# A load of attention values moved to a later place in a DMA queue, in a hybrid encoder block on one core

## The chip, the cores and the metric

The kernel runs on one core of one Trainium2 chip. The metric is the time of one execution on the device, in microseconds (us); lower is better.

## The reference, cut to what matters

One encoder layer over 1024 tokens of width 1024: RMSNorm, one input projection, then two groups of heads that read the same input, one output projection with a residual add, a gated FFN with a short convolution, a last RMSNorm. Group A is a bidirectional scan (RWKV-7), group B a windowed attention with distance penalties and a learned sink. The change lies in the loop in which both groups are computed together.

```python
def step(S, inp):                      # group A, 1024 tokens, two directions z
    rt, wt, kt, vt, at, bt = inp
    Sa = jnp.einsum('zbhij,zbhj->zbhi', S, at)
    S = S * wt[..., None, :] + Sa[..., :, None] * bt[..., None, :] + vt[..., :, None] * kt[..., None, :]
    return S, jnp.einsum('zbhij,zbhj->zbhi', S, rt)
...
    s = jnp.einsum('bnqhgd,bnkhd->bnhgqk', qb, kb).astype(f32) * (D ** -0.5)     # group B
    s = s - slopes[:, :, None, None] * dist.astype(f32)
    s = jnp.where(valid[None, :, None, None], s, MASK_VALUE)
    p = jax.nn.softmax(jnp.concatenate([s, sink_col], axis=-1), axis=-1)[..., :-1]
    o = jnp.einsum('bnhgqk,bnkhd->bnqhgd', p.astype(v.dtype), vb)
```

`vb` is a band of three blocks of 128 rows of the values: a query block needs the block before it, its own, and the one after it.

## The kernel before

Each engine has one program, and semaphores tie them together. The scan is computed in chunks of 32 tokens, 32 of them for each direction; four chunks make one pass, so there are eight passes (i = 0 to 7), and each pass has four steps (q = 0 to 3). Every step works on one chunk of each direction. In the same pass the scores of query block i are computed (heads group g = 0 in steps 0 and 1, g = 1 in steps 2 and 3), and the probabilities and the value product of block i - 1 are finished.

**TensorE (`chunk_steps`).** A step issues, in this order: the products with the chunk's own values (L912) and with the state S (L921); scores (L863) in even steps or transposes of probabilities (L873) in odd ones; the products with the inverses (L944); in odd steps, the transposes of a third part and the first third of the value product, `values(i - 1, g, (0,), ...)` (L889); then the state's update (L959) and the output (L968); in odd steps last the other two thirds of the value product (L889). The engine takes its instructions in order. So what waits at L889 in step 1 holds back L959 of the same step, and with it the state. `values(i - 1, ...)` waits ahead of its first third for the values of block i - 1:

```python
                        pe.wait_ge(val_full, 16 * i + 16)
```

**VectorE.** In each step it copies results to SBUF (L1928, L1936), adds to the state and scales it (L1947, L1950, behind L959), and works on the softmax. In passes 5 to 7 it also centres, in steps 1 and 2, two tiles of the scan's output (`y_centre`, L1898 to L1904) that SyncE has read back from DRAM (`y_d`). In step 1 that follows L1947, L1950 and the three small `maxima` operations.

**ScalarE** copies the other half of the results, computes the exponentials and copies the scan's output to `Ys` (L1347, semaphore `Y_out`).

**SyncE** is the queue of nearly all DMAs of this loop. It runs through a list in order and stops at each wait. In pass i it issues, for slot 0: the store of output 0 (`store_y`, four DMAs, L516), that of output 1, then `load_scan(i + 1, 0)`; for slot 1: queries and keys of the next pass (`load_qk`, L470), the store of output 2, the distances (L474), the store of output 3, the values of block i (`load_values(i)`, L477, 192 KB, into the one buffer `vs`), and `load_scan(i + 1, 1)`. A `load_scan` is ten DMAs: two of 768 KB (L455), four of the inverses (L460), four of `v_d` (L463). At the end of passes 4 to 6 it also reads back two tiles of `y_d` (`load_y`, L528, two DMAs of 512 KB). What `load_scan(i + 1, 1)` brings is read from step 2 of pass i + 1 on. Ahead of `load_values(i)` stands a wait for `o_mm`, which says that TensorE has finished the value product of block i - 1 and `vs` is free. Pass 7 is written out behind the loop; its values go to a buffer of their own, `vs_last`.

**GpSimd** reads the input x again into SBUF, eight DMAs of 512 KB, once the output of pass 1 is computed (L1596).

Of the kernel before, what the change touches and what calls it, by code (L numbers as in the profile page):

```python
# [40 lines left out]
NC = T // C  # L41
# [12 lines left out]
FREE = 1  # L54
# [25 lines left out]
def hymba_block(nc, a):  # L80
    with ExitStack() as ctx:
# [3 lines left out]
        def sem(name):  # L85
            return ctx.enter_context(nc.semaphore(name))
# [222 lines left out]
        s = {n: sem(n) for n in names}  # L309
# [73 lines left out]
        def _(sp):  # L383
# [40 lines left out]
            for j in range(NPAIR):  # L424
                last = j == NPAIR - 1
# [23 lines left out]
            def load_scan(i, slot, given=True, inverses=True):  # L449

                for z in range(2):
                    c = (4 * i + 2 * slot) if z == 0 else (i * -4 + (NC - 2 - 2 * slot))
                    both = (2 * i + slot) if z == 0 else (i * -2 + (NC // 2 - 1 - slot))
                    if given:
                        sp.dma_start(AGB[slot][:, z].rearrange("p m j n -> p (m j n)"),  # L455
                                     scan_d[z, bass.ds(both, 1)].rearrange("o p m j n -> (o p) (m j n)"))\
                          .then_inc(scan_full[slot], 16)
                    for e in range(2):
                        if inverses:
                            sp.dma_start(TIs[slot][64 * e:64 * e + C, z], TI_d[z, e][:, bass.ds(c, 2)])\  # L460
                              .then_inc(scan_full[slot], 16)
                        if given:
                            sp.dma_start(UV[slot][64 * e + C:64 * e + 2 * C, z].rearrange("p c j i -> p c (j i)"),  # L463
                                         v_rows[e][:, bass.ds(c, 2), :]).then_inc(scan_full[slot], 16)

            def load_qk(n):

                for dst, src in ((qs, q_d.rearrange("j p t -> p j t")[:, :, bass.ds(n * P, P)]),
                                 (ks, kk_d.rearrange("g p t -> p g t")[:, :, bass.ds(n * P, BAND)])):
                    sp.dma_start(dst, src).then_inc(qk_full, 16)  # L470

            def load_distances(n):

                sp.dma_start(nd, a["negdist"][bass.ds(n, 1)].rearrange("o p n -> (o p) n")).then_inc(nd_full, 16)  # L474

            def load_values(n, dst=vs, full=val_full):
                sp.dma_start(dst, va_d.rearrange("(b p) n -> p b n", p=P)[:, bass.ds(n, 3), :]).then_inc(full, 16)  # L477
# [32 lines left out]
            def store_y(i, q):  # L510

                sp.wait_ge(s["Y_out"], 4 * i + q + 1 + FREE)
                for z in range(2):
                    c = 4 * i + q if z == 0 else i * -4 + (NC - 1 - q)
                    for e in range(2):
                        sp.dma_start(y_rows[z, bass.ds(c, 1), e].rearrange("o t n -> (o t) n"),  # L516
                                     Ys[q % 2][64 * e + C:64 * e + 2 * C, z])\
                          .then_inc(ys_stored[q % 2], 16)

            def load_y(r, tiles_):  # L520

                for slot, n in enumerate(tiles_):
                    sp.wait_ge(ys_stored[slot], 128 * r + 128 * YT + FREE)
                sp.sem_inc(passed, 1)
                for slot, n in enumerate(tiles_):
                    sp.wait_ge(yin_used[slot], r + FREE)
                    sp.sem_inc(passed, 1)
                    sp.dma_start(yin[slot], y_d[:, bass.ds(n * P, P)].rearrange("z p n -> p z n"))\  # L528
                      .then_inc(y_full[slot], 16)

            for first, last in ((0, 1), (1, YT - 1), (YT - 1, NC // 4 - 1)):
                with sp.Fori(first, last) as i:
                    for slot in range(2):
                        if slot == 1:
                            sp.wait_ge(s["sc_mm"], 8 * i + 8)
                            load_qk(i + 1)
                        store_y(i, 2 * slot)
                        if slot == 1:
                            sp.wait_ge(s["sc_out"], 8 * i + 8)
                            load_distances(i + 1)  # L540
                        store_y(i, 2 * slot + 1)
                        if slot == 1:
                            sp.wait_ge(s["o_mm"], 2 * i + FREE)
                            load_values(i)
                        sp.wait_ge(s["Y_mm"], 4 * i + 2 * slot + 2)
                        sp.wait_ge(s["S_mm"], 4 * i + 2 * slot + 2)
                        load_scan(i + 1, slot)
                    if first == YT - 1:
                        load_y(i - (YT - 1), (i * -1 + (NC // 4 - 1), i))
            def load_weights(slot, n, src, kn=KD):  # L550

                sp.wait_ge(wt["lo"][slot], n + SPLITS[slot] + FREE)
                sp.dma_start(w_raw[slot][:, 0:kn], src).then_inc(wt["full"][slot], 16)

            load_values(NC // 4 - 1, vs_last, last_full)
            for q in range(4):
                store_y(NC // 4 - 1, q)
# [62 lines left out]
            for gi in range(len(GROUPS)):  # L620
                for i in range(KD // 2):
                    for slot in range(2):
                        last = gi == len(GROUPS) - 1 and i == KD // 2 - 1
# [1648 lines left out]
```

## Time and profile before

| | |
|---|---|
| median of 3 runs | 1454.77 us (1452.99 to 1455.56) |
| the profiled execution | 1455.56 us, its span 1453.8 us |
| TensorE busy | 1321.5 us (91%) |
| VectorE busy | 869.3 us (60%) |
| ScalarE busy | 551.8 us (38%) |
| mean granted TensorE clock | 0.941 of full speed |
| DMA over the span | 179.52 MB, mean 123 GB/s |
| the eight passes of the loop | some 365 to 617 us from the start |

A row of the timeline gives start, duration, engine, line, operation, operands and count; in square brackets stands the idle time of the engine before it and what ended that. SPq is the DMA queue of SyncE. "Landing" is the time from the issue of a DMA to the moment its data are there. The granted clock is the share of TensorE's full clock.

### The profile page before, as it was taken

To read this page: it belongs to the slowest core of one execution; us is meant where nothing else is said; L and a number is where in the kernel's file an instruction comes from. 1 tells how busy PE (TensorE), PEld (TensorE's weight loads), DVE (VectorE), ACT (ScalarE), POOL (GpSimd) and SP (SyncE) were. 2 spreads that over 40 slices of the span, in tenths; PEclk is the share of its full clock that TensorE was granted. 3 is DMA by queue.
4 is the path that set the end of the run, shared out by engine and by line. 5 is a ranking of instruction groups with operands and counts; after the bars stand their busy time and mean duration, and the time that the engine had idled before them with its cause. 6 is when DMAs were issued, how large, how long until landed. Compare 5 with 4: busy or idle time off the path is not lost.

```text
span 1453.8 us, 28394 instructions
## 1 busy us (share of the span) xinstructions
PE 1321.5 (91%) x11292; PEld 1034.9 (71%) x11292; DVE 869.3 (60%) x1071; ACT 551.8 (38%) x760; POOL 169.2 (12%) x165
## 2 busy tenths in 40 slices
PE   6999899985888987888968999999999999999996
PEld 2476676773665665657857788888888887888875
DVE  4977677896564776754258655556555673232235
ACT  3725525310464766662125333333333341121121
POOL 1000100120010000030100422222222200000000
PEclk9999999997587998889979999999999999999998
DMA  5046856884566676411410222222222256222113
GB/s 201 19 118 174 189 143 174 198 240 102 156 201 210 209 222 180 144 62 44 159 58 0 87 87 87 87 87 87 87 87 80 79 178 240 87 87 97 43 33 116
DMA packets 154788, 179.52 MB, mean 123 GB/s; under 512 B 61648, under 2 KB 117008, under 8 KB 154736
## 3 DMA queue, kind: packets, MB, share of 16 engines
q1 hardware_dynamic: 141568, 152.69, 35.7%
q10 hardware_dynamic: 9264, 14.19, 3.1%
q0 software_dynamic: 3904, 11.93, 2.7%
q8 instruction: 34, 0.56, 0.2%
q14 instruction: 18, 0.15, 0.0%
HBM read 121.16 MB, written 57.54 MB: 123 GB/s over the span
## 4 chain that ended last, share of the span: by engine, by line
PE 70%; DVE 15%; DMA 4%; ACT 4%; issue 3%; SPq 1%; POOL 1%; ACTq 1%; DVEq 0%; POOLq 0%
PE banks L1061 26%; PE banks L683 16%; PE banks L665 6%; PE banks L1096 5%; PE banks L671 3%; DVE work L1844 2%; DVE work L1840 2%; PE banks L921 2%; PE banks L863 2%; DMA work<-in_w_in 2%; PE banks L647 1%; PE banks L873 1%; PE banks L944 1%; PE banks L959 1%; DVE op L1638 1%
## 5 line engine op out<-in xcount | busy, mean ns | idle before, releaser
L1061 PE MATMUL banks<-op,sw_hi 128*128 128x512 f32 x1176 | 364.2, 391 | 4.9 <-DVE hT L2040 4.3
L1061 PEld LDWEIGHTS banks<-op,sw_hi 128*128 128x128 f32 x1176 | 221.9, 189 | 52.1 <-DVE sw_lo L1638 4.9
L1061 PE MATMUL banks<-op,sw_lo 128*128 128x512 f32 x588 | 229.7, 391 | 0.0
L1990 DVE TENSOR_TENSOR xT<-xT,banks 128x1024 f32<-128x1024 f32 x24 | 29.3, 1220 | 169.8 <-PE banks L683 157.1
L1061 PEld LDWEIGHTS banks<-op,sw_lo 128*128 128x128 f32 x588 | 111.0, 189 | 23.2
L1412 ACT ACTIVATE sw_hi<-work 128x1024 fp32r<-128x1024 f32 (+1 forms) x63 | 75.8, 1204 | 123.0 <-PE banks L1061 112.5
L1638 DVE TENSOR_TENSOR sw_lo<-work,sw_hi 128x1024 fp32r<-128x1024 f32 (+1 forms) x63 | 89.8, 1425 | 39.3 <-ACT sw_hi L1412 39.3
L665 PE MATMUL banks<-ph_hi,pw_hi 128*128 128x512 f32 x272 | 87.7, 404 | 7.0 <-DVE pw_lo L1638 3.6
L665 PE MATMUL banks<-ph_hi,pw_lo 128*128 128x512 f32 x272 | 85.8, 397 | 0.0
L683 PE MATMUL banks<-g_hi,down_hi 128*128 128x512 f32 x256 | 79.7, 393 | 3.4 <-DVE g_lo L1638 2.3
L683 PE MATMUL banks<-g_lo,down_hi 128*128 128x512 f32 x256 | 79.5, 392 | 0.0
L683 PE MATMUL banks<-g_hi,down_lo 128*128 128x512 f32 x256 | 79.2, 391 | 0.0
L1612 POOL TENSOR_TENSOR work<-work 128x512 f32<-128x512 f32 x21 | 27.1, 1289 | 384.6 <-DMA work<-in_w_gu 299.1
L1369 ACT ACTIVATE down_hi<-work 128x1024 fp32r<-128x1024 f32 (+1 forms) x18 | 18.5, 1035 | 140.3 <-PE banks L683 140.3
L665 PEld LDWEIGHTS banks<-ph_hi,pw_hi 128*128 128x128 f32 x272 | 51.2, 193 | 22.7 <-issue 10.3
L671 PE MATMUL banks<-ph_lo,pw_hi 128*128 128x512 f32 x272 | 64.4, 389 | 0.0
L1448 ACT ACTIVATE hT<-banks,par 128x1024 f32<-128x1024 f32 x21 | 23.5, 1117 | 107.4 <-DVE banks L2057 107.4
L665 PEld LDWEIGHTS banks<-ph_hi,pw_lo 128*128 128x128 f32 x272 | 52.5, 193 | 11.4
L921 PE MATMUL banks<-work 64*64 64x64 f32 x1024 | 45.8, 253 | 14.2 <-DVE work L1853 10.0
L671 PEld LDWEIGHTS banks<-ph_lo,pw_hi 128*128 128x128 f32 x272 | 51.1, 188 | 10.6
L683 PEld LDWEIGHTS banks<-g_hi,down_hi 128*128 128x128 f32 x256 | 48.2, 189 | 14.2 <-DVE g_lo L1638 2.7
L683 PEld LDWEIGHTS banks<-g_lo,down_hi 128*128 128x128 f32 x256 | 48.6, 190 | 10.2
(246 smaller groups left out, 2459.6 us busy)
## 6 DMA issues: line engine op xcount, KB each, us to landing
work<-scan_d SPq DMA_DIRECT2D x32, 768.0 KB, 4.7
work<-in_w_gu SPq DMA_DIRECT2D x88, 256.0 KB, 4.5
scan_d<-work SPq DMA_DIRECT2D x16, 1024.0 KB, 5.4
g_d<-hT SPq DMA_DIRECT2D x22, 512.0 KB, 2.9
scan_d<-work SPq DMA_DIRECT2D x32, 256.0 KB, 6.5
work<-in_w_down SPq DMA_DIRECT2D x16, 512.0 KB, 3.8
work<-in_w_in ACTq DMA_DIRECT2D x15, 512.0 KB, 3.8
work<-g_d SPq DMA_DIRECT2D x15, 512.0 KB, 4.6
```

Source lines behind the costliest of these rows:

```text
L665: pe.matmul(out[:, h * HALF:(h + 1) * HALF], w_[:, k, :], ph_hi[:, k, h * HALF:(h + 1) * HALF], start=(k == 0 and w_ is pw_hi[slot]), stop ...
L671: mm = pe.matmul(out[:, h * HALF:(h + 1) * HALF], pw_hi[slot][:, k, :], ph_lo[:, k, h * HALF:(h + 1) * HALF], start=False, stop=(k == KD - 1))
L683: mm = pe.matmul(out[:, h * HALF:(h + 1) * HALF], wp[slot][:, k, :], xp[k][:, h * HALF:(h + 1) * HALF], start=(opens and k == (ks or range ...
L863: pe.matmul(banks[:, 4 + h, 0:BAND], qs[64 * e:64 * e + 64, 2 * g + hh, :], ks[64 * e:64 * e + 64, g, :], start=True, stop=True).then_inc( ...
L921: mm = pe.matmul(XY[z][h, j * HD:(j + 1) * HD], ARs[slot][h, z, j, c2 * 64:c2 * 64 + 64], S[h, z, j, :], start=False, stop=(j == NPAIR - 1 ...
L1061: mm = pe.matmul(banks[:, 3 * slot + bank, :], w[:, n, k * P:(k + 1) * P], x[n][:, k, :], start=(opens and k == 0 and p_ == 0), stop=(k == ...
L1096: mm = pe.matmul(banks[:, 6 * slot + i % 2, :], w[m][:, k, :], x[g][:, token_half[h]], start=(k == 0 and p_ == 0), stop=(k == fn - 1 and p ...
L1412: act.activation(sw_hi[:, lo_:hi_, :], wsrc[slot][:, lo_:hi_], ACT.Copy).then_inc(fs["w_hi"], 1)
L1638: tt(out, x, hi.bitcast(F32), ALU.subtract).then_inc(done, 1)
L1840: tt(out, M[z][:, :, left, row].unsqueeze(3).broadcast_to(shape), TI[z][:, :, row, have].unsqueeze(2).broadcast_to(shape), ALU.mult).then_ ...
L1844: tt(TI[z][:, :, left, have], TI[z][:, :, left, have], out, ALU.add).then_inc(s["sol_row"], 1)
L1990: tt(x, x, product, ALU.add).then_inc(added[slot], 1)
```

## The change

`load_values(i)` with its wait leaves slot 1 of pass i. It is issued in slot 0 of the next pass instead, ahead of that pass's first `store_y`, which is behind `load_scan(i + 1, 1)` and, in passes 4 to 6, behind `load_y`. The values of block 6 are loaded behind the loop. The wait is for the same count as before.

```diff
                         if slot == 1:
                             sp.wait_ge(s["sc_mm"], 8 * i + 8)
                             load_qk(i + 1)
+                        elif last > 1:
+                            sp.wait_ge(s["o_mm"], 2 * i - 2 + FREE)
+                            load_values(i - 1)
                         store_y(i, 2 * slot)
                         if slot == 1:
                             sp.wait_ge(s["sc_out"], 8 * i + 8)
                             load_distances(i + 1)
                         store_y(i, 2 * slot + 1)
-                        if slot == 1:
-                            sp.wait_ge(s["o_mm"], 2 * i + FREE)
-                            load_values(i)
                         sp.wait_ge(s["Y_mm"], 4 * i + 2 * slot + 2)
                         sp.wait_ge(s["S_mm"], 4 * i + 2 * slot + 2)
                         load_scan(i + 1, slot)
...
+            sp.wait_ge(s["o_mm"], 2 * (NC // 4 - 2) + FREE)
+            load_values(NC // 4 - 2)
             load_values(NC // 4 - 1, vs_last, last_full)
```

## Rows read from the trace of the kernel before

**Rows 1.** Stretches of passes 2 and 3: length, busy time per engine, clock, DMA.
```profile
424.30:463.30 39.00, 30.74 (x710) 22.17 (x708) 19.09 (x40) 19.74 (x47) 3.97 (x8) 0.74 0.75 249
463.30:488.40 25.10, 24.12 (x706) 17.60 (x704) 19.01 (x40) 19.55 (x47) 0.00 (x0) 1.00 0.73 217
```
**Rows 2.** Timeline, SyncE's queue between passes 3 and 4.
```profile
490.40 0.41 SPq L477 DMA_DIRECT2D work<-va_d  x1
491.07 0.38 SPq L455 DMA_DIRECT2D work<-scan_d  x1
...
495.95 0.33 SPq L463 DMA_DIRECT2D work<-v_d  x1
```
**Rows 3.** Timeline, TensorE in pass 4, steps 1 to 3.
```profile
498.17 0.65 PE L889 MATMUL banks<-work 128*64 128x256 f32 x4
...
500.97 0.69 PE L912 MATMUL banks<-work 32*64 32x64 f32 x32
...
506.56 0.69 PE L912 MATMUL banks<-work 32*64 32x64 f32 x32 [0.22 <-DVE work L1947]
```
**Rows 4.** All eight issues of L477: us to landing.
```profile
DMA to landing us min/median/max: 2.3/2.5/9.7
```
**Rows 5.** DMA issues, windows of last v_d loads, passes 2 and 4: KB, landing.
```profile
work<-v_d SPq DMA_DIRECT2D x1, 64.0 KB, 13.1
...
work<-v_d SPq DMA_DIRECT2D x1, 64.0 KB, 4.6
```
**Rows 6.** Timeline, SyncE's queue and TensorE between passes 1 and 2, pass 2.
```profile
426.48 0.41 SPq L477 DMA_DIRECT2D work<-va_d  x1
...
432.44 0.33 SPq L463 DMA_DIRECT2D work<-v_d  x1
...
436.48 0.65 PE L889 MATMUL banks<-work 128*64 128x256 f32 x4 [2.34 <-DMA work<-va_d]
...
445.62 1.13 PE L912 MATMUL banks<-work 32*64 32x64 f32 x32 [5.43 <-DMA work<-v_d]
...
454.82 1.13 PE L912 MATMUL banks<-work 32*64 32x64 f32 x32
```
**Rows 7.** Timeline, between passes 0 and 1: queue, then TensorE.
```profile
396.68 0.42 SPq L463 DMA_DIRECT2D work<-v_d  x1
...
404.42 0.65 PE L889 MATMUL banks<-work 128*64 128x256 f32 x4
```
**Rows 8.** Timeline, pass 5: queue, TensorE, VectorE.
```profile
522.29 1.06 SPq L528 DMA_DIRECT2D work<-y_d  x2
...
523.31 0.65 PE L889 MATMUL banks<-work 128*64 128x256 f32 x4
...
528.11 0.69 DVE L1898 TENSOR_TENSOR work<-work 128x512 f32<-128x512 f32 x1 [1.47 <-DMA work<-y_d]
```
**Rows 9.** Timeline, pass 7: queue, TensorE, VectorE.
```profile
592.41 1.06 SPq L528 DMA_DIRECT2D work<-y_d  x2
593.68 0.38 SPq L477 DMA_DIRECT2D work<-va_d  x1
...
594.07 0.65 PE L889 MATMUL banks<-work 128*64 128x256 f32 x4
...
598.49 0.69 DVE L1898 TENSOR_TENSOR work<-work 128x512 f32<-128x512 f32 x1 [1.09 <-DMA work<-y_d]
```
**Rows 10.** DMA issue of L477 at 593.68: KB, landing.
```profile
work<-va_d SPq DMA_DIRECT2D x1, 192.0 KB, 6.7
```
**Rows 11.** Timeline, pass 6: queue, TensorE, VectorE.
```profile
555.97 1.06 SPq L528 DMA_DIRECT2D work<-y_d  x2
...
561.42 0.65 PE L889 MATMUL banks<-work 128*64 128x256 f32 x4
...
564.70 0.69 DVE L1898 TENSOR_TENSOR work<-work 128x512 f32<-128x512 f32 x1
```
**Rows 12.** Timeline, TensorE: a stall in pass 7 and the matmuls behind it.
```profile
603.23 1.08 PE L944 MATMUL banks<-work 32*32 32x64 f32 x32 [3.09 <-ACT work L1326]
```

## The prediction

> **What bounds the kernel now.** I read the page's chain of waits first, then the timeline of each engine over the loop of eight passes, then SyncE's queue with its landings, since the change touches that queue alone.
>
> TensorE is busy for 91% of the span, and within the loop the passes differ. Pass 3 takes 25.1 us at full clock and has no wait to speak of; pass 2 takes 39.0 us at a mean clock of 0.74, and the DMA moves more in it [rows 1]. The reader is to see that TensorE's own order of work sets a clean pass: steps 1 and 2 follow without a gap, and L912 of step 2 starts 2.80 us after L889 of step 1 [rows 3]. In passes 5 and 7 VectorE waits in step 1 for the read-back of `y_d` (1.47 and 1.09 us), and that wait is what the next step hangs on [rows 8, 9]. In pass 2 TensorE waits 2.34 us for the values and 5.43 us for the scan's data [rows 6]. Everything behind the loop needs its result, so a microsecond lost here is one lost at the end.
>
> Outside the loop nothing of the change is issued.
>
> **What it removes.** Ahead of `load_scan(i + 1, 1)` and `load_y` one DMA issue goes away: from L477 to the first L455 are 0.67 us [rows 2]. These loads are issued 0.67 us sooner. In a clean pass the scan's data are early anyway (the last is issued at 495.95 and lands 4.6 us later, at 500.55, for a step that starts at 500.97 [rows 2, 3, 5]), so it is worth nothing there. Where a wait ends on them (in pass 2, and for `y_d` in passes 5 and 7) it could be worth up to 0.67 us each, if nothing else came in its place.
>
> The wait for `o_mm` costs nothing at either place: the count is reached when TensorE has finished the value product of the block before, and at the new place a whole `load_scan` has gone by since. Behind it in the queue stands `store_y(i, 0)`, 0.54 us later than now (the cadence of the ten DMAs, 491.07 to 495.95 over nine steps [rows 2]); the output it stores is needed by a read-back a pass or more later. I price that at 0, and at 0.5 us if it is late.
>
> **What it adds: values that come late.** The value load is now issued behind ten DMAs. Its time is that of the last `v_d` issue, plus 0.54, less 0.67. TensorE needs it at L889 of step 1. After landing I add 0.1 us (432.44 plus 13.1 is 445.54, and the matmul it released starts at 445.62 [rows 5, 6]).
>
> What the landing takes is the unknown. With an empty queue ahead it is 2.5 us (the median of eight [rows 4]); the load that stands right behind a `load_scan` and two `y_d` loads, that of `vs_last`, took 6.7 us [rows 9, 10]; the last DMA of a `load_scan` took 4.6 us in pass 4's and 13.1 us in pass 2's [rows 5]. The moved load will stand in just such places, so I take the row of the neighbour ahead of it: 4.6 behind a scan load, 6.7 behind a scan load and `y_d`, 13.1 in the jam of pass 2. The other end is 2.5.
>
> The Trainium skill (DMA: Bandwidth & Descriptors, "Queues, rings and completion order") says that an SDMA engine consumes descriptors in ring order, but that completion is not FIFO per issuing engine. If completions out of order let this load overtake, the sum would be that of the first rival, 1.0 us; if ring order decides, it is the 19.7 us below. The 6.7 us of a value load behind other loads speaks for waiting in line [rows 10].
>
> Pass by pass, in the times of the kernel before:
>
> - Pass 1: issue at 396.68 - 0.13 = 396.55, landing even with 6.7 at 403.25; needed at 404.42 [rows 7, 10]. Hidden, 0.
> - Pass 2: issue 432.31, landing 445.4, so L889 starts at 445.5 instead of 436.48. The wait of 5.43 us for the scan data disappears in it, but the rest of step 1 (2.80 us, or some 4.6 at half clock) now follows: L912 of step 2 at 448.3 to 450.1 instead of 445.62. That is 2.7 to 4.5; I take 3.6. (4.6 is 2.80 times 9.20 / 5.59, the length of step 2 in this pass, 445.62 to 454.82, over that in pass 4, 500.97 to 506.56 [rows 3, 6].)
> - Pass 4: issue 495.82, landing 500.42, L889 at 500.5 instead of 498.17: 2.3. Pass 3 has the same pattern: 2.3.
> - Pass 5: two `y_d` loads go ahead. In pass 7 the next load is issued 1.27 us after the first of them [rows 9], so 522.29 + 1.27 - 0.67 = 522.89, landing with 6.7 at 529.6, L889 at 529.7 instead of 523.31. Behind it come the state's update and VectorE's work up to L1898, which in pass 6, where VectorE does not wait, is 564.70 - 561.42 = 3.3 us [rows 11]. So L1898 starts at 533.0 instead of 528.11 [rows 8]: 4.9. The wait for `y_d` is covered by it.
> - Pass 6: issue 556.57, landing 563.3, L889 at 563.4 instead of 561.42 [rows 11]: 2.0.
> - Pass 7: issue 593.01, landing 599.7, L889 at 599.8, L1898 at 603.1 instead of 598.49 [rows 9]: 4.6.
>
> Sum: 0 + 3.6 + 2.3 + 2.3 + 4.9 + 2.0 + 4.6 = 19.7 us.
>
> **The clock.** Of the six stalls of TensorE in this loop between 1.9 and 3.1 us, five were followed by matmuls at the lower of the two clock levels (the last of them is shown: after 3.09 us of idle time L944 takes 1.08 us [rows 12]); a step then costs 9.20 instead of 5.59 us, 3.6 more [rows 3, 6]. Passes 5 to 7 and 2 have such spells now, and I charge them nothing new. Passes 3 and 4 have none; each gets a stall of 2.3 us. I take most of one slow step each, 2.5 us: 5 us together. From below it is 0 (no spell), from above two slow steps each, 14.4 us.
>
> Total 24.7 us. The profiled execution took 1455.56, so 1480.3; it lies 0.8 above the median of the three runs, so I give 1479.5.
>
> **Bounds.** If the loads land sooner: 9.7 in pass 2 (what this load took in the jam [rows 4]) makes it 0; 2.5 in passes 3 and 4 leaves L889 at 498.4 or 0.3 each; 4.6 instead of 6.7 in the others gives 2.8, 0 and 2.5. Sum 5.9, no spell: 1460.7. If all goes to the upper ends: 4.5 + 4.6 + 4.9 + 2.0 + 4.6 = 20.6, and 14.4 of slow steps: 35.0 or 1489.8.
>
> **The rivals.**
> 1. *The load overtakes* and lands 2.5 us after issue everywhere. Then pass 2 gains 0.7, passes 3 and 4 lose 0.3 each, pass 5 loses 0.7 (522.89 + 2.6 + 3.3 = 528.8), pass 6 nothing, pass 7 loses 0.4: 1.0 in all, 1455.8. For it: the median of the eight landings is 2.5 [rows 4]. Against it: those stood behind the small stores of L516 alone, and the two that had more ahead of them took 6.7 and 9.7. Chance 5%.
> 2. *Faster.* The values come before L889 asks for them, and the waits on loads in passes 2, 5 and 7 end 0.67 us sooner: 2.0 us, and one slow spell (3.6 us) fewer if the wait of pass 2 or 5 falls under what lowers the clock: 5.6 us, 1449.2. It decides if no row of L889 ends on `va_d`. Against it: needed at 498.17 and issued at 495.82, a landing below 2.35 us is asked for, and 2.3 is the least of all eight. Chance 3%.
> 3. *The clock stays low* once the new stalls of passes 3 and 4 have let it fall, as in pass 2 (0.74 [rows 1]): four slow steps in each, 2 x 14.4 = 28.8, with 19.7 it is 48.5, or 1502.5. For it: pass 2 spends most of its 39.0 us so [rows 1]. Against it: its stalls are longer. Chance 5%.
> 4. The forecast, with or without its clock term: 87%.
>
> A change of 0.2% (2.9 us) is about what a measurement of this kernel can tell from none. Slower by more: 92% (forecast and rival 3); within: 5%; faster by more: 3%. The range from 1463 to 1492 holds the forecast's bounds but for their corners, and leaves rivals 1 to 3 out.
>
> **What the changed profile would show.** In passes 2 to 7, L889 of step 1 has an idle time ended by DMA `va_d`: in the list of who waited for whom six such waits, some 11, 2, 2, 6, 2 and 6 us, 29 us in all against 2.3 now. The landing of L477 has a median over 4.5 us. The waits of L1898 for `y_d` in passes 5 and 7 and of L912 for `v_d` in pass 2 are gone. Passes 3 and 4 are 27.5 us or longer, at a clock below 1.00. Before pass 0 and behind the loop nothing moves but by the shift. It would be wrong if L477's landing stays at 2.5 us, or if passes 3 and 4 keep their 25.1 us.

## The result, and the profile after

The change makes the kernel slower. Its four executions have a median of 1480.39 us (1475.38 to 1482.23) against 1455.16 us (1452.99 to 1456.78, four executions) of the kernel before; the ratio is 1.0169, 95% interval 1.014 to 1.0198, or 20 to 29 us. Forecast were 1479.5 us and the range 1463 to 1492. The execution that was profiled is a fifth one, not counted among the four, and quicker than all of them: 1469.68 us, span 1467.9, 14.1 us more than the span of before. In one experiment further down (late_half) a single execution ran at a granted clock of 0.633 and took 2229 us; it is left out of that experiment's time.

First the list of waits of the changed kernel, 360 to 660 us (total, times, longest), and the landings of all issues of L477. The value product's line is now L891, the chunk products' L914.

```profile
PE banks L891 <- DMA work<-va_d: 31.9, 6, 12.1
DVE work L1900 <- DMA work<-y_d: 1.3, 1, 1.3
```
```profile
DMA to landing us min/median/max: 3.9/5.7/12.4
```

TensorE waits six times for the values, once in each of the passes 2 to 7, where it waited once before, 2.34 us; 29 us had been forecast. The landing's median rose from 2.5 [rows 4] to 5.7 us. VectorE waits for `y_d` once, late in pass 7, in place of three times.

The timeline of pass 4, SyncE's queue and TensorE, answers to [rows 2, 3]:

```profile
490.14 0.69 PE L914 MATMUL banks<-work 32*64 32x64 f32 x32
...
496.98 0.33 SPq L463 DMA_DIRECT2D work<-v_d  x1
497.82 0.40 SPq L477 DMA_DIRECT2D work<-va_d  x1
498.49 0.34 SPq L516 DMA_DIRECT2D y_d<-work  x1
...
502.80 0.65 PE L891 MATMUL banks<-work 128*64 128x256 f32 x4 [2.82 <-DMA work<-va_d]
...
505.60 0.69 PE L914 MATMUL banks<-work 32*64 32x64 f32 x32
```

The load leaves behind the last `v_d` load, 7.68 us after the pass began, and its data release TensorE at 12.66; before, that matmul started 9.76 us after the start of the pass (498.17 less 488.41, where the pass begins). Its successor, the start of step 2, is as far behind it as before (2.80 us).

Passes 2, 5, 6 and 7, TensorE and VectorE, answer to [rows 6, 8, 9, 11]; L1900 is the `y_centre` line that was L1898:

```profile
420.46 0.69 PE L914 MATMUL banks<-work 32*64 32x64 f32 x32
...
442.38 1.12 PE L891 MATMUL banks<-work 128*64 128x256 f32 x4 [12.08 <-DMA work<-va_d]
...
447.41 1.13 PE L914 MATMUL banks<-work 32*64 32x64 f32 x32
448.47 1.94 PE L923 MATMUL banks<-work 64*64 64x64 f32 x32
450.33 0.92 PE L865 MATMUL banks<-work 64*128 64x384 f32 x4
...
454.22 0.69 PE L914 MATMUL banks<-work 32*64 32x64 f32 x32 [0.22 <-DVE work L1949]
...
533.48 1.12 PE L891 MATMUL banks<-work 128*64 128x256 f32 x4 [5.47 <-DMA work<-va_d]
...
537.66 0.69 DVE L1900 TENSOR_TENSOR work<-work 128x512 f32<-128x512 f32 x1
...
572.29 1.12 PE L891 MATMUL banks<-work 128*64 128x256 f32 x4 [4.23 <-DMA work<-va_d]
...
576.47 0.69 DVE L1900 TENSOR_TENSOR work<-work 128x512 f32<-128x512 f32 x1
...
610.88 1.12 PE L891 MATMUL banks<-work 128*64 128x256 f32 x4 [5.05 <-DMA work<-va_d]
...
615.06 0.69 DVE L1900 TENSOR_TENSOR work<-work 128x512 f32<-128x512 f32 x1
```

Then the loop pass by pass, passes 1 to 7 (the last up to the first gate matmul behind the loop): stretch, length, busy time of TensorE, its weight loads, VectorE, ScalarE, GpSimd, granted clock, DMA share, GB/s.

```profile
385.71:420.46 34.75, 31.39 (x704) 23.31 (x705) 19.43 (x40) 20.38 (x47) 0.28 (x1) 0.76 0.58 165
420.46:461.20 40.74, 27.68 (x706) 19.92 (x704) 19.05 (x40) 19.61 (x47) 3.98 (x8) 0.79 0.72 239
461.20:490.14 28.94, 25.76 (x706) 18.44 (x704) 19.06 (x40) 19.60 (x47) 0.00 (x0) 0.94 0.66 190
490.14:518.17 28.03, 24.23 (x706) 17.65 (x705) 19.05 (x40) 19.60 (x47) 0.00 (x0) 1.00 0.69 194
518.17:557.29 39.12, 30.28 (x707) 21.16 (x705) 25.45 (x54) 22.30 (x52) 0.00 (x0) 0.81 0.56 170
557.29:595.12 37.83, 30.08 (x706) 21.56 (x705) 24.92 (x49) 22.73 (x51) 0.00 (x0) 0.79 0.57 173
595.12:646.31 51.19, 36.48 (x754) 25.16 (x753) 32.71 (x70) 33.96 (x78) 0.00 (x0) 0.87 0.40 126
```

Against the same stretches of before (35.87, 38.96, 25.14, 25.13, 32.28, 37.58 and 48.11 us) the loop took 17.5 us more. It began 2.7 us earlier (385.71 against 388.44), and what follows it took 0.7 us less: 17.5 - 2.7 - 0.7 = 14.1. This trace, of the quickest of the five executions, accounts for no more, so whether the other executions lose their 25 us in the same places was the first question.

### The profile page after: what moved, and what is told of

It is laid out like the page before. It is cut to its first block, busy times and chain, and to the rows that moved or that the text cites. A ratio compares the mean times of both kernels' runs of the same rounds, so it can differ in the third digit from the quotient of the medians.

```text
span 1467.9 us, 28394 instructions
## 1 busy us (share of the span) xinstructions
PE 1317.7 (90%) x11292; PEld 1028.0 (70%) x11292; DVE 869.9 (59%) x1071; ACT 551.6 (38%) x760; POOL 169.6 (12%) x165
## 4 chain that ended last, share of the span: by engine, by line
PE 68%; DVE 14%; DMA 5%; ACT 4%; issue 4%; SPq 3%; POOL 1%; ACTq 1%; DVEq 0%; POOLq 0%
PE banks L1063 26%; PE banks L685 16%; PE banks L667 6%; PE banks L1098 4%; PE banks L673 3%; DMA work<-va_d 3%; DVE work L1846 2%; DVE work L1842 2%; PE banks L923 2%; PE banks L649 2%; PE banks L891 1%; DMA work<-in_w_in 1%; PE banks L865 1%; PE banks L961 1%; DVE op L1640 1%
## 5 line engine op out<-in xcount | busy, mean ns | idle before, releaser
L891 PE MATMUL banks<-work 128*64 128x256 f32 x192 | 36.2, 499 | 35.1 <-DMA work<-va_d 31.9
```

The source lines that it names most:

```text
L891: mm = pe.matmul(banks[64 * e:64 * e + 64, 7, 0:2 * P], vs[:, kb, HD * g:HD * g + HD], PT[:, kb, e].rearrange("p a b -> p (a b)"), start=( ...
```

## The experiments

Times are medians, ratios those to the kernel before on the same chip, with 95% intervals. A difference in us that is given with a ratio is the ratio less 1 times 1455.

### again: the changed kernel a second time

No edit.

> The changed kernel once more, for a second trace. If the cost lies in the late values, TensorE again waits about 32 us at L891 for them, six times, each within 0.5 us of the first trace (12.1, 2.2, 2.8, 5.5, 4.2, 5.1), and what differs from run to run is the granted clock; time 1475 to 1482, and this trace's passes 3 or 4 then show a slow stretch where the first had none. If instead the waits themselves vary with the state of the DMA queues, the six waits move by more than 1 us each.

Measured 1483.54 us, a little above the 1475 to 1482 expected, ratio 1.0165 (1.0101 to 1.0229), profiled execution 1485.45, span 1483.6. The waits, then the same seven stretches of this trace:

```profile
PE banks L891 <- DMA work<-va_d: 30.0, 6, 8.7
```
```profile
392.95:431.87 38.92, 35.03 (x711) 25.46 (x707) 19.98 (x42) 20.69 (x47) 0.90 (x2) 0.68 0.54 145
431.87:471.15 39.28, 29.55 (x710) 21.17 (x708) 18.63 (x36) 19.43 (x46) 3.34 (x7) 0.76 0.74 246
471.15:500.24 29.09, 25.71 (x706) 18.48 (x704) 18.99 (x40) 19.55 (x47) 0.00 (x0) 0.94 0.65 189
500.24:530.85 30.61, 27.19 (x706) 19.45 (x704) 19.04 (x40) 19.59 (x47) 0.00 (x0) 0.89 0.64 180
530.85:571.10 40.25, 30.28 (x706) 21.16 (x704) 25.45 (x54) 22.14 (x52) 0.00 (x0) 0.78 0.55 163
571.10:609.50 38.40, 30.48 (x706) 22.00 (x704) 25.01 (x49) 22.98 (x52) 0.00 (x0) 0.79 0.59 171
609.50:660.82 51.32, 36.46 (x755) 25.17 (x753) 32.60 (x69) 33.88 (x78) 0.00 (x0) 0.83 0.40 125
```

The loop takes 24.8 us more than before (267.87 against 243.07). Two waits moved by more than was expected: pass 2's is 8.75 instead of 12.08 us, pass 5's 6.61 instead of 5.47; the other four are within 0.4 us. The sum of the waits is 1.9 us less and the loop 7.3 us longer than in the first trace; the clock is lower in five of the seven stretches and the same in two. Pass 1, which has no wait for values, takes 38.92 us at a clock of 0.68 against 34.75 at 0.76; pass 4 with a wait 0.4 us shorter takes 2.6 us longer, at 0.89 against 1.00. TensorE is busy for 214.7 us in the seven stretches against 205.9, with the same program. So outside passes 2 and 5 the loads are late alike in both executions, and what makes the second loop longer is not more waiting but slower matmuls, at the lower clock.

### ahead_of_y and mid_scan: how late is too late

```diff
 # ahead_of_y: load_values(i) behind load_scan(i + 1, 1), ahead of load_y
                         load_scan(i + 1, slot)
+                        if slot == 1:
+                            sp.wait_ge(s["o_mm"], 2 * i + FREE)
+                            load_values(i)
 # mid_scan: the same two lines between the two halves of load_scan(i + 1, 1)
                 for z in range(2):
+                    if between and z == 1:
+                        between()
```

> The values are loaded behind load_scan but ahead of the two y_d loads. If the landing is the neighbour's ahead of it in the queue (4.6 us behind a scan load, 6.7 behind y_d), passes 2 to 4 cost what they cost in the changed kernel, and L889 of passes 5, 6 and 7 waits some 3, 0 to 1 and 3 us in place of 5.5, 4.2 and 5.1; the read-back comes 0.5 us later. 8 to 12 us less than the changed kernel: 1468 to 1472. If only the order against load_scan mattered, the time stays at 1478 to 1482.

Measured 1465.57 us, ratio 1.007 (1.0045 to 1.0094): 10 us slower than before, and 14 us quicker than the changed kernel (1.0165 less 1.007). That is a little better than expected (1468 to 1472). The waits of its trace:

```profile
PE banks L889 <- DMA work<-va_d: 22.1, 6, 10.7
```

Passes 5, 6 and 7 wait 3.11, 2.82 and 0.51 us in place of 5.47, 4.23 and 5.05; expected were 3, 0 to 1 and 3, so passes 6 and 7 came the other way round. The waits of passes 3 and 4 are as in the changed kernel, 2.25 and 2.79 us. By these two ratios, the two 512 KB loads ahead of the values are worth more than half of the loss.

> The values are loaded between the two halves of load_scan, five DMAs (2.7 us) later than before the change, five sooner than after it. If only lateness past L889 costs, they land by some 497 in pass 4 for a need at 498.2, no wait in passes 3 to 7, pass 2 costs up to 2 us: 1454 to 1458. If each microsecond of delay in the queue costs (a rival: the place in the queue itself), about half of the 25 us: 1465 to 1469.

Measured 1454.16 us, ratio 0.9983 (0.9956 to 1.0009): no difference. Its waits, and passes 3 and 4:

```profile
PE banks L891 <- DMA work<-va_d: 7.5, 1, 7.5
```
```profile
464.00:489.10 25.10, 24.12 (x706) 17.61 (x704) 19.01 (x40) 19.55 (x47) 0.00 (x0) 1.00 0.73 217
489.10:514.20 25.10, 24.11 (x706) 17.64 (x704) 19.01 (x39) 19.54 (x47) 0.00 (x0) 1.00 0.77 219
```

Five DMAs later than before, the load makes TensorE wait only in the jam of pass 2, and the kernel is no slower; ten DMAs later (ahead_of_y) it costs 10 us, and ten DMAs and the two `y_d` loads later (the change) some 24. So the loss is not proportional to the place in the queue. In passes 3 and 4 it begins where the data pass the moment at which TensorE asks for them.

### resident_plus_load: the queue as in the change, without the wait

```diff
+        vs_all = Carve(WA_AT + 2 * WPART + 2 * NPAIR * HD)(NT + 2, P)
+        vs_idle = Carve(XG_AT + 2 * T + 3 * P)(3, P)
...
-            def load_values(n, dst=vs, full=val_full):
+            def load_values(n, dst=vs_idle, full=val_full):
...
+                        if slot == 1 and last == 1:
+                            sp.dma_start(vs_all, va_d.rearrange("(b p) n -> p b n", p=P)).then_inc(last_full, 16)
...
-            load_values(NC // 4 - 1, vs_last, last_full)
...
-                    if full:
-                        pe.wait_ge(full, 16)
-                    else:
-                        pe.wait_ge(val_full, 16 * i + 16)
+                    pe.wait_ge(s["vs_ready"], NC // 4 if full else i + 1)
...
+                pool.tensor_copy(vs if n < NC // 4 - 1 else vs_last, vs_all[:, n:n + 3]).then_inc(s["vs_ready"], 1)
```

> All ten blocks of values are loaded once in pass 0 and GpSimd copies the three of each pass; SyncE still issues the changed kernel's load at its place with its wait, but into a buffer that nobody reads. If the cost is TensorE's wait for late values, all of it goes: 1448 to 1456. If it is what the moved load does to the queue (store_y and the next loads later, the DMA engines busy at another time), the time stays near 1478 to 1482.

Measured 1453.77 us, ratio 0.9984 (0.9958 to 1.0009). SyncE issues the moved load at the changed kernel's place (median landing 5.4 us), and no matmul waits for it; passes 3 and 4 take 25.1 and 25.2 us. The queue differs from the changed kernel's in two places alone: one load of all values (640 KB) more in pass 0, and the one into `vs_last` less. The whole loss is gone with the wait. The 0.54 us by which `store_y` comes later, and the DMA traffic at another time, cost nothing that can be told.

### early_half and late_half: do the passes add up

```diff
-            for first, last in ((0, 1), (1, YT - 1), (YT - 1, NC // 4 - 1)):
+            for first, last in ((0, 1), (1, YT - 1), (YT - 1, YT), (YT, NC // 4 - 1)):
...
-                        elif last > 1:
+                        elif 1 <= first <= YT - 1:        # late_half: elif first >= YT:
                             sp.wait_ge(s["o_mm"], 2 * i - 2 + FREE)
                             load_values(i - 1)
...
+                        if slot == 1 and first >= YT - 1: # late_half: last <= YT - 1
+                            sp.wait_ge(s["o_mm"], 2 * i + FREE)
+                            load_values(i)
```

> The load is moved for the values of blocks 0 to 3 alone (needed in passes 1 to 4). If the cost is the wait at L889 pass by pass, passes 2 to 4 cost as in the changed kernel's first trace (1.8, 3.8 and 2.9 us in length) and passes 5 to 7 nothing: 7 to 12 us, 1463 to 1468. If the cost of the late values is carried by the clock through the loop, the sum of the two halves differs from the whole by more than 4 us.

> The load is moved for the values of blocks 4 to 6 alone (needed in passes 5 to 7, behind the y_d loads). If the cost is the wait pass by pass: 6.8, 0.3 and 4.3 us in the first trace, more by the sum (4.9, 2.0, 4.6): 11 to 15 us, 1467 to 1471. With the other half it should add up to the whole change's 25.

Measured: early_half 1470.23 us, ratio 1.0095 (1.0062 to 1.0128), or 13.8 us; late_half 1464.8 us, ratio 1.0065 (1.0044 to 1.0085), or 9.5 us. The sum, 23.3 us, agrees with the whole change's 24 (1.0165 and 1.0169), though the intervals of the two halves together leave 15 to 31. The split is not as I expected it from the first trace: the early passes cost more than 7 to 12 and the late ones less than 11 to 15. In early_half's trace, passes 3 and 4:

```profile
467.70:496.70 29.00, 25.80 (x710) 18.56 (x708) 19.09 (x40) 19.64 (x47) 0.00 (x0) 0.94 0.64 190
496.70:529.00 32.30, 28.50 (x706) 20.22 (x704) 18.96 (x39) 19.52 (x47) 0.00 (x0) 0.84 0.61 171
```

Waits of 2.23 and 2.81 us, as in the first trace, but 11.0 us more than the 50.3 of before, at clocks of 0.94 and 0.84. The first trace is the mildest of four with these two waits: 57.0, 59.7, 61.3 (early_half) and 61.4 us (ahead_of_y) for the two passes together. Less 50.3 and the waits of 5 us, 2 to 6 us are left, 4.6 on the mean. (late_half has no trace that can be set beside the others.)

### filled_after and filled_before: the clock

```diff
+                    if g == 0 and not full:
+                        pe.wait_ge(s["sc_out"], scored)
+                        pe.wait_ge(s["o_out"], blk + FREE)
+                        for n in range(12):
+                            pe.matmul(banks[:, 7, BAND:HALF], ident[:, :], ones[:, :], start=True, stop=True)
                     if full:
```

> The changed kernel with twelve 128x128 matmuls (of constants, into columns that nobody reads) ahead of TensorE's wait for the values in step 1 of passes 1 to 7. At 1.09 us for eight of that size they take 1.6 us at full clock, which lies inside the waits of 2.2 us and more in passes 2 to 7 and costs 1.6 us in pass 1. If the waits of passes 3 and 4 also cost by letting the clock fall, it stays at 1.00 there, and passes 3 and 4 together take 55 to 56 us in place of 56.9 to 61.4: 1475 to 1481. If the clock falls all the same, they take 57 to 62 us and the time is 1481 to 1486.

> The kernel before the change with the same twelve matmuls. They have no wait to lie in but in pass 2: six times 1.6 us, 1463 to 1467, and 28.3 us for pass 3 at most. If TensorE has slack in step 1 that the trace did not show, less: 1455 to 1460.

Measured: filled_after 1474.74 us, ratio 1.0115 (1.0079 to 1.0151), 16.7 us over before; filled_before 1463.68 us, ratio 1.006 (1.0037 to 1.0082), 8.7 us over before. Passes 3 and 4, first of filled_after, then of filled_before:

```profile
464.90:492.80 27.90, 26.92 (x730) 20.38 (x728) 19.06 (x40) 19.60 (x47) 0.00 (x0) 1.00 0.68 196
492.80:520.70 27.90, 26.92 (x734) 20.41 (x732) 19.12 (x40) 19.65 (x47) 0.00 (x0) 1.00 0.69 198
```
```profile
456.40:484.20 27.80, 26.82 (x730) 20.35 (x728) 19.03 (x40) 19.59 (x47) 0.00 (x0) 1.00 0.68 198
484.20:512.00 27.80, 26.82 (x730) 20.36 (x728) 19.05 (x40) 19.59 (x47) 0.00 (x0) 1.00 0.69 199
```

The fill stands in passes 1 to 6; pass 7 takes its values from `vs_last` and has none. It is larger than I sized it: 27.8 - 25.1 = 2.7 us a pass, not 1.6. (Each plain matmul has two records of some 0.12 us; the row I had sized it from was one of transposes, with one each.) It covers the waits of passes 3 and 4: filled_after's list has four waits for the values, those of passes 2, 5, 6 and 7, and the 55.8 us of passes 3 and 4 are within 0.2 us of filled_before's 55.6.

```profile
PE banks L896 <- DMA work<-va_d: 13.8, 4, 5.4
```

With the waits full of matmuls the clock stays at 1.00, where four traces with the waits idle have 57.0 to 61.4 us. With twelve more matmuls in each of six passes the changed kernel is quicker by some 7 us, if the ratios are taken as they stand (1.0115 against 1.0165); they come from different chips and their intervals overlap, so that gain is not shown. That the lowered clock is a cost of its own beside the wait is shown for passes 3 and 4; its size for the whole kernel stays open.

### resident and other_queue: the value loads taken off SyncE's queue

```diff
 # resident: as resident_plus_load, but without the load that nobody reads
 # other_queue: no value load on SyncE; on GpSimd
+            for n in range(2):
+                pool.wait_ge(s["o_mm"], 2 * n + FREE)
+                load_values(n)
             pool.wait_ge(s["Y_mm"], 8)
...
+            for n in range(2, NC // 4 - 1):
+                pool.wait_ge(s["o_mm"], 2 * n + FREE)
+                load_values(n)
+            load_values(NC // 4 - 1, vs_last, last_full)
```

> One load of all values in pass 0, copies of three blocks per pass on GpSimd, no load in the passes. Against the kernel before, the wait of 2.3 us for values in pass 2 goes and SyncE's queue is 0.67 us shorter per pass. By the wait theory 2 to 6 us less than before: 1450 to 1454; a rival is that pass 2 hangs on the scan's data anyway and the rest is hidden: 1455 to 1457, no difference.

> The per-pass load is issued by GpSimd as soon as the buffer is free, SyncE has none. The scan's loads and y_d are issued 0.67 us sooner, nothing is late. If GpSimd's queue lands it within 5 us, no wait at L889 but in pass 2: 1452 to 1457. Rival: a transfer issued by GpSimd takes longer than the 8 us it has, then L889 waits in every pass: 1460 or more.

Measured: resident 1452.46 us, ratio 0.9995 (0.9971 to 1.0018); other_queue 1453.48 us, ratio 0.9992 (0.9969 to 1.0014). Neither can be told from the kernel before. The wait for values in pass 2 is gone in both, and the wait for the scan's data there has grown into its place:

```profile
PE banks L908 <- DMA work<-v_d: 7.5, 1, 7.5
```

That is resident's; it was 5.4 us, and 2.34 for the values. GpSimd's queue lands the loads in 2.9 us (median). The Trainium skill (DMA: Bandwidth & Descriptors, "Rules for kernel authors") says that spreading DMAs over several issuing engines does not help bandwidth, since all share the same 16 engines, and saves only issue time. This pair shows the second half: the issue saved on SyncE's queue bought no time that can be told (0.9995 and 0.9992). No run here tests the half on bandwidth.

## Why the prediction was right

**Values late in line.** Right, and what carries the result: six waits, 31.9 us, against a forecast of six and 29. With the order of the queue kept and the wait taken away (resident_plus_load) nothing of the loss is left. The landing of the neighbour ahead was the right row: 4.7 us in pass 4 against 4.6 forecast; behind the `y_d` loads 5.1 to 5.9 against 6.7. The issue itself came later than I had it, in pass 4 0.84 us behind the last `v_d` issue in place of 0.54, which adds to the lateness there and in passes 5 and 6 offsets part of the shorter landings. Rival 1, overtaking with 2.5 us, is refuted: the least landing in this place is 3.9 us. The Trainium skill's rule of ring order (DMA: Bandwidth & Descriptors, "Queues, rings and completion order") is what these landings agree with. No run here shows a value load that overtakes, but a small store does: in pass 4 the first 32 KB store of `store_y`, issued at 498.49, 0.67 us behind the values, landed at 502.0 and the values at 502.5.

```profile
work<-va_d SPq DMA_DIRECT2D x1, 192.0 KB, 4.7
...
y_d<-work SPq DMA_DIRECT2D x1, 32.0 KB, 3.5
```

**Pass by pass**, the shift of the marker that I used, measured from the start of the pass. Pass 3: L891 2.3 us later, as forecast. Pass 4: 2.9, forecast 2.3. Pass 5: `y_centre` at 19.49 us instead of 14.57, 4.9 later, forecast 4.9. Pass 7: 19.94 instead of 15.09, 4.85, forecast 4.6. Pass 6: 19.18 instead of 18.88, 0.3, forecast 2.0. Here the term was mis-sized: the kernel before had L889 of this pass at 15.6 us, since TensorE waited 1.96 us for ScalarE in step 0 and went on at the low clock (step 1 began 8.8 us after step 0); here step 1 began 6.5 us after step 0, and L891 at 15.0 in spite of a wait of 4.23 us. Its `y_d` wait is covered, as was said; in steps 1 and 2 of passes 5 to 7 no wait of `y_centre` is left. The kernel before, then the changed one, in step 0 and at the start of step 1 of pass 6:

```profile
550.39 0.65 PE L944 MATMUL banks<-work 32*32 32x64 f32 x32 [1.96 <-ACT work L1326]
...
554.62 1.13 PE L912 MATMUL banks<-work 32*64 32x64 f32 x32
```
```profile
563.79 0.69 PE L914 MATMUL banks<-work 32*64 32x64 f32 x32 [0.22 <-DVE work L1949]
```

**Pass 2** was mis-sized too: 1.8 us (first trace) and 0.3 (second) instead of 3.6. The start of step 2 did come late, 26.95 us after the start of the pass instead of 21.31, and that is 5.6 us, more than the 3.6 forecast. What gave it back is the clock: before, steps 2 and 3 took 17.65 us, and TensorE was still at the low level when step 3 began (454.82 [rows 6]); after, they took 13.8, and from 450.33, 8 us after the restart, the matmuls have their full-clock durations. I had thought only of the work that is pushed behind the wait.

**The clock** had 5 us of the forecast, for passes 3 and 4. Four traces give 2 to 6, 4.6 on the mean, and filled_after shows that it goes away if the wait is filled with matmuls. The first trace alone would have said less than half of it: its pass 4 stayed at a clock of 1.00, where the forecast had passes 3 and 4 both below. That passes 5 to 7 would take nothing more was too simple: pass 5 is 6.8 and 8.0 us longer where its marker moved 4.9 in the first trace.

**What it removes** was priced at nothing at the end, and resident and other_queue, which keep that part and add no lateness, show 0.9995 and 0.9992. Rival 2 falls with it. Rival 3, a clock that stays low through passes 3 and 4, is in none of the traces: the lowest is 0.84, and 0.74 was asked for. (Its time was added up wrongly: 1454.8 and 48.5 are 1503.3, not 1502.5; nothing hangs on it.)

**The number** is closer than the working deserves. The median of the four executions lies 0.9 us above the forecast, but in length passes 2 and 6 together cost 2.0 us (first trace) and 1.1 (second) instead of 5.6, and pass 5 cost 6.8 and 8.0 instead of 4.9. Pass 1, forecast at 0, was 1.1 us shorter than before in the first trace and 3.0 longer in the second. That these cancel is luck; the six late loads and the size of most of their waits are not.

What stays open is why executions of one kernel differ by 10 us and more in the clock before and within the loop; pass 1 alone, where nothing waits for values, ranges from 34.75 to 38.92 us in the two traces of the changed kernel.

## What to carry to other kernels

In this kernel a load's place in the queue cost nothing until its data passed the moment of use. From there a pass that had run without waits lost the whole wait, and a share of the clock on top in most executions; a pass with other waits or slow stretches lost more or less than its wait (pass 5 7 to 8 us for 5.5 to 6.6, pass 6 under 1 for 4.2 to 4.5). So read the slack of each load (need less landing) before moving it, and take the landing from a load that already stands behind the same neighbours. In an in-order engine look for what is queued behind the waiting instruction: here the state's update of the scan, which everything else hangs on. Removing an issue from a busy queue was worth nothing where the next wait, for the bulk of the data, ended at the same time.

## What the runs showed of the hardware

With a wait of TensorE of 2.2 to 2.8 us in it, a pass that otherwise ran at a granted clock of 1.00 came down to 0.94, 0.89 or 0.84 in seven of eight cases (passes 3 and 4 of four traces), but not in every one: the wait of 2.82 us in pass 4 of the first trace was followed by full speed throughout. With twelve 128x128 matmuls on constants (2.7 us) in place of the wait it stayed at 1.00 in both passes of filled_after. And a longer idle time is not always worse: behind the wait of 12.08 us in pass 2 the slow stretch was over by 450.33, some 8 us after the restart, while in the kernel before, where two waits of 2.34 and 5.43 us ended 9 us apart, matmuls were still slow at 454.82, 9 us after the second restart. Among DMAs of one queue, a 32 KB store issued 0.67 us behind a 192 KB load landed 0.5 us ahead of it.
